# Layer 0's memory rows normed inside the query-key projection, and its memory keys split into two halves placed at different points of the program

## The chip, the cores and the metric

The kernel runs on one NeuronCore of a Trainium2 chip. The core has a matrix engine (PE, also TensorE), a vector engine (DVE), a scalar engine (ACT), a general engine (POOL) and a queue engine that issues transfers (SP). Each runs its own instruction list in the order in which it is written; they meet only at semaphores. The metric is the device time of one execution in microseconds (us), the median of several.

## The reference

One inference step of a two-layer encoder over 256 prompt tokens and 64 sample tokens, width 1024, 4 heads. Only layer 0 up to its cross-attention matters here:

```python
u = rmsnorm(x, g_mix)                       # 320 rows
q, k, v, o, ig, lf = mlstm_project(u, ...)  # u @ w_in: query-key (2048 columns), value, output gate, small gates
C_new = g_state * C + einsum('bshd,bshe->bhde', k * w_s, v)       # the new matrix memory ("state")
hn = ((h - mean(h)) * rsqrt(var(h) + EPS)) * g_head               # "head" norm, per head and row
x = x + (hn * sigmoid(o)) @ w_out                                 # the output projection ("out")
mn = rmsnorm(mem_prompt, g_mem)             # 256 memory rows, read from the input alone
k, v = mn @ w_k, mn @ w_v                   # memory keys (returned, and used next), memory values
x = x + cross_attend(rmsnorm(x, g_xattn), k, v, w_q, w_o)
```

After it come the expert mixer of layer 0 (most of the time), and layer 1 with the same parts. The memory rows and keys depend on the inputs alone, so they may be computed anywhere ahead of the cross-attention.

## The kernel before

All engines' programs are written out by hand; nothing is scheduled by a tool. A weight matrix is cut into chunks of 512 columns (2 MB), loaded by SP into the two halves of `w_ring`; the list `WEIGHTS` gives their order, and a chunk's load waits until the chunk two places ahead of it has been used up (`w_lo_ready`, line 510). Every weight is split into a high and a low part so that three matrix products give nearly full precision: ACT copies the high part into `w_split` (line 1236), another engine, mostly POOL, subtracts to get the low part (line 467), and PE multiplies. `w_split` holds four quarters, each used again as soon as PE is done with it, so ACT and POOL run less than one block ahead of PE.

A chunk is read by PE in one of two ways. In `feature_major` (the query-key projection `qk`, lines 819 to 821) a block is 128 columns, four quarters, 24 products; a chunk is four blocks. In `token_major` (`v`, `o`, `out`, the memory keys; lines 854, 851 and 859) a step is one of eight values of k, with two quarters; ACT's `upper_chunk` prepares a chunk in four groups of four quarters. Group 0 stands ahead in ACT's program (part 0), groups 1 to 3 follow (part 1), and other ACT work may be put behind each of them through the argument `behind`.

PE's results go through four PSUM banks in turn ("jobs" of the table `STAGES`): PE may write a job's bank only when the job four places earlier has been emptied by DVE or ACT.

The order on PE in layer 0 is: transposes of the normed rows (`mixn0`), `qk`, the small gates (line 874), `v`, `o`, the scores and head products, the prompt states (`statep`, line 954), the transposes of the gated heads (`yT`, line 963), the sample states (line 969), `out`, then the transposes of the memory rows (`memT0`, line 801), the memory keys in two chunks (`memk0`), the transposes of the normed x (`xn0`) and the rest of the attention.

Between `statep` and `yT`, ACT and DVE do the head norm: ACT takes the root of `sdev` (line 1307), DVE makes three small arrays, ACT scales the heads tile by tile (line 1312, four instructions a tile), DVE multiplies each by the gate (line 1743). ACT also copies the states out of their banks (`keep_state`, line 1302). The memory rows (`mem_prompt`, 1 MB) are loaded by SP late in the head products. ACT computes the squares of two tiles behind the `yT` copies (`mem_stats`, line 1210), DVE norms them (`memory_row`, line 1755) behind the sample states.

```python
            stage("qk", t_in["w_qk"])
            stage("vo", t_in["w_vo"])
            stage("out", t_in["w_out"])
```

These are SP's first loads of weights; the memory rows come after them.

Of the kernel before, what the change touches and what calls it, by code (L numbers as in the profile page):

```python
# [9 lines left out]
P = 128  # L10
# [43 lines left out]
    ("memT0", 4, 0), ("memk0", 4, 0),  # L54
    ("xn0", 6, 0), ("memkT0", 4, 0), ("xq0", 8, 0), ("sc0", 12, 0), ("memv0", 4, 0), ("av0", 16, 0), ("xo0", 6, 0),
# [3 lines left out]
    ("memT1", 4, 0), ("memk1", 4, 0),  # L59
# [24 lines left out]
def steps_at(b):  # L84
# [10 lines left out]
WEIGHTS = [("qk", 4), ("vo", 4), ("out", 2), ("memk0", 2), ("xq0", 2), ("memv0", 2), ("xo0", 2), ("pq0", 4),  # L95
           ("U0", 64), ("memk1", 2), ("xq1", 2), ("memv1", 2), ("xo1", 2), ("pq1", 4), ("U1", 64)]
# [144 lines left out]
def build(nc, t_in, t_out):  # L241
    with ExitStack() as ctx:
# [93 lines left out]
        mk = view(arena, 6656, 2, D)  # L336
# [3 lines left out]
        memxs = [view(arena, at, 2, D) for at in (2560, 17152)]  # L340
# [148 lines left out]
        def _(sp):  # L489
# [26 lines left out]
            stage("qk", t_in["w_qk"])  # L516
            stage("vo", t_in["w_vo"])
            stage("out", t_in["w_out"])
            for l in range(2):
                if l == 0:  # L520

                    sp.wait_ge(d_emptied, DJ["mix"] + 20)
                    sp.dma_start(memxs[0], t_in["mem_prompt"].rearrange("(b p) d -> p b d", p=P)).then_inc(mem_loaded, 16)
                chunk(f"memk{l}", 0, t_in["w_xk"][l][0])
# [5 lines left out]
                chunk(f"memk{l}", 1, t_in["w_xk"][l][1])  # L530
# [95 lines left out]
            sp.wait_ge(mem_stored, 64)  # L626
# [8 lines left out]
        def _(pool):  # L635
# [37 lines left out]
            for l in range(2):  # L673
# [10 lines left out]
                lower_group(pool, f"memk{l}", 0, 0)  # L684
                pool.wait_ge(d_emptied, DJ[f"memk{l}"] + 4)
                pool.dma_start(t_out["mem_k"][l].rearrange("(b p) d -> p b d", p=P), mk).then_inc(mem_stored, 16)
# [85 lines left out]
        def _(pe):  # L772
# [92 lines left out]

            pe.wait_ge(ident_loaded, 16)
            u_transposes("mixn0", 0)
            feature_major("qk", 4, "mixn0")
            pe.wait_ge(u32_ready, 1)
# [81 lines left out]
            for b in range(KD):  # L951
                bank = d_bank(DJ["statep"] + b)
                for t in range(2):
                    last = pe.matmul(bank[:, 0:VA], kw[:, t, b * P:(b + 1) * P], v_aug[:, t, b // 2, :], start=t == 0, stop=t == 1)
                last.then_inc(d_filled, 1)
            n = DJ["yT"]
# [17 lines left out]
            def memory(l):  # L974

                mt = ((0, P), (P, P))
                transposes(f"memT{l}", lambda t, rows, b: u[0:rows, t, b * P:(b + 1) * P], mt, 2 * l, mu_ready)
                for c in range(2):
                    token_major(f"memk{l}", f"memk{l}", c, mt, base=2 * c, parts=(mT_hi, mT_lo),
                                k_ready=lambda k: DJ[f"memT{l}"] + 3 + k // 4)  # L980

            def turn_memory_keys(l):

                pe.wait_ge(d_emptied, DJ[f"memk{l}"] + 4)
                for j in range(4):
                    bank = d_bank(DJ[f"memkT{l}"] + j)
                    for b in range(2):
                        for t in range(2):
                            last = pe.transpose(bank[:, b * MEM + t * P:b * MEM + (t + 1) * P],
                                                mk[:, t, (2 * j + b) * P:(2 * j + b + 1) * P], ident)  # L990
# [185 lines left out]
        def _(act):  # L1176
# [23 lines left out]
            def mem_stats(l):  # L1200
                if l == 0:
                    act.wait_ge(y_ready, 12)
# [4 lines left out]
                for t in range(2):  # L1207
                    if l and t:
                        act.wait_ge(pool_stored, 32)
                    step(act.activation(u[:, t, :], memxs[l][:, t, :], ACT.Square, accum_out=mss[:, t:t + 1]))  # L1210
                    act.activation(mstd[:, t:t + 1], mss[:, t:t + 1], ACT.Sqrt, bias=eps_c, scale=1.0 / D
                                   ).then_inc(mstd_ready, 1)
# [53 lines left out]
            upper("qk", 0, 1, 2, 3)  # L1266
            upper_chunk("vo", 0, 0)
            act.wait_ge(gate_abs, 1)
# [19 lines left out]
            upper_chunk("out", 0, 0)  # L1288
# [15 lines left out]
            for b in range(4):  # L1304
                keep_state(b)
            act.wait_ge(var_ready, 1)
            act.activation(sdev, sdev, ACT.Sqrt, bias=eps_c).then_inc(sdev_ready, 1)
            act.wait_ge(norm_ready, 1)
            for t, (off, rows) in enumerate(TILES):
# [4 lines left out]
                if t == 0:  # L1314
                    for b in range(4, KD):
                        keep_state(b)
# [30 lines left out]
            def memory(l):  # L1347
                upper_chunk(f"memk{l}", 0, 0)
                copy_transposes(f"memT{l}", ((0, P), (P, P)))
                upper_chunk(f"memk{l}", 0, 1)  # L1350
                upper_chunk(f"memk{l}", 1, 0)
                act.wait_ge(d_filled, DJ[f"memT{l}"] + 4)
                upper_chunk(f"memk{l}", 1, 1, lambda t: row_stats(f"xn{l}", t))
# [845 lines left out]
```

## Time and profile before

| | before |
|---|---|
| median of 3 runs | 2441.26 us (2435.92 to 2441.88) |
| the profiled execution's own time | 2443.15 us |
| its span, first to last instruction | 2441.3 us |
| PE busy | 2363.6 us, 97% of the span |
| DVE, ACT, POOL busy | 1497.8, 1279.5, 1449.9 us |
| mean granted TensorE clock | 0.987 of full |

The profile counts a span from the first to the last instruction; the execution's own time has about 2 us more around it. PE is busy nearly all of the span, so the time can fall only where PE waits, where its clock is granted at half, or where it gets less work. All that the change touches lies in the first 280 us, and in a few waits of layer 1.

### The profile page before, as it was taken

What the parts mean: (1) busy time and instruction counts of PE and PEld (TensorE: products, weight loads), DVE (VectorE), ACT (ScalarE), POOL (GpSimd) and SP (SyncE); (2) the same over time, 40 slices, a digit from 0 to 9 for tenths busy, and PEclk for the clock granted to TensorE, in tenths of its full rate; (3) what the DMA queues carried; (4) which work ended last, traced back from release to release, by engine and by line L of the source; (5) the groups of instructions that cost most, each with busy time, mean ns of one, the idle gap of its engine ahead of it and who ended that gap; (6) DMA issues with size and microseconds to landing.
All of it is one profiled execution on the core that took longest, in us unless ns stands there. A gap on an engine that the chain in (4) does not pass through costs nothing.

```text
span 2441.3 us, 43727 instructions
## 1 busy us (share of the span) xinstructions
PE 2363.6 (97%) x13862; PEld 2097.5 (86%) x13862; DVE 1497.8 (61%) x3045; ACT 1279.5 (52%) x2864; POOL 1449.9 (59%) x1800
## 2 busy tenths in 40 slices
PE   7999999999999999999999999999999999999998
PEld 7766878998989999888887777998999999888886
DVE  3244544897754432688886553898674431688886
ACT  4334544455765555454544544455775555545544
POOL 6633436688668888773210336689668888774210
PEclk9998999999999999999999999999999999999999
DMA  5323433244688886899997333243688886899994
GB/s 205 125 91 130 165 138 121 104 149 138 227 293 263 270 275 214 307 353 320 351 334 284 141 142 112 82 152 133 222 279 279 272 276 228 289 348 317 362 339 160
DMA packets 219860, 548.60 MB, mean 225 GB/s; under 512 B 49569, under 2 KB 135585, under 8 KB 194414
## 3 DMA queue, kind: packets, MB, share of 16 engines
q1 hardware_dynamic: 135790, 403.93, 48.2%
q0 software_dynamic: 31168, 116.22, 12.9%
q10 hardware_dynamic: 52800, 27.27, 3.9%
q8 instruction: 42, 0.69, 0.1%
q14 instruction: 60, 0.49, 0.1%
HBM read 478.81 MB, written 68.55 MB: 224 GB/s over the span
## 4 chain that ended last, share of the span: by engine, by line
PE 63%; POOL 13%; DVE 12%; issue 9%; ACT 2%; DMA 1%; POOLq 0%; SPq 0%; ACTq 0%; DVEq 0%
PE psum L1050 28%; POOL w_split L710 12%; PE psum L819 7%; PE psum L821 6%; PE psum L820 6%; PE psum L854 5%; PE psum L859 3%; PE psum L1107 2%; DVE arena L1874 1%; DVE arena L1912 1%; PE psum L1072 1%; PE psum L1005 1%; DVE arena L1914 1%; PE psum L1023 1%; DVE arena L1844 1%
## 5 line engine op out<-in xcount | busy, mean ns | idle before, releaser
L710 POOL TENSOR_TENSOR w_split<-w_ring,w_split 128x256 fp32r<-128x256 f32 x1152 | 891.5, 790 | 239.8 <-ACT w_split L1370 185.3
L819 PE MATMUL psum<-uT_split,w_split 128*128 128x320 f32 x2560 | 815.6, 319 | 23.8 <-POOL w_split L710 15.7
L821 PE MATMUL psum<-uT_split,w_split 128*128 128x320 f32 x2560 | 794.4, 310 | 0.0
L820 PE MATMUL psum<-uT_split,w_split 128*128 128x320 f32 x2560 | 794.2, 310 | 0.0
L1370 ACT ACTIVATE w_split<-w_ring 128x256 fp32r<-128x256 f32 x1152 | 472.9, 418 | 469.0 <-PE psum L821 441.2
L819 PEld LDWEIGHTS psum<-uT_split,w_split 128*128 128x128 f32 x2560 | 484.4, 189 | 44.2 <-POOL w_split L710 29.3
L1050 PE MATMUL psum<-v_hl,p_hl 128*128 128x512 f32 x2064 | 483.2, 389 | 2.0 <-DVE p_hl L2025 1.9
L820 PEld LDWEIGHTS psum<-uT_split,w_split 128*128 128x128 f32 x2560 | 485.1, 189 | 0.0
L821 PEld LDWEIGHTS psum<-uT_split,w_split 128*128 128x128 f32 x2560 | 484.2, 189 | 0.0
L1050 PEld LDWEIGHTS psum<-v_hl,p_hl 128*128 128x128 f32 x2064 | 386.8, 188 | 85.1 <-DVE p_hl L2025 3.3
L2019 DVE TENSOR_TENSOR arena<-arena 128x256 f32<-128x256 f32 x256 | 177.5, 730 | 339.7 <-ACT arena L1499 295.5
L467 POOL TENSOR_TENSOR w_split<-w_ring,w_split 128x256 fp32r<-128x256 f32 x328 | 240.6, 750 | 115.9 <-ACT w_split L1236 102.3
L1482 ACT ACTIVATE v_hl<-w_ring 128x1024 fp32r<-128x1024 f32 x172 | 182.3, 1060 | 228.4 <-PE psum L1050 203.8
L1236 ACT ACTIVATE w_split<-w_ring 128x256 fp32r (+1 forms) x416 | 157.7, 412 | 238.8 <-PE psum L859 167.9
L2030 DVE TENSOR_TENSOR v_hl<-w_ring,v_hl 128x1024 fp32r<-128x1024 f32 x172 | 211.7, 1231 | 100.3 <-ACT v_hl L1482 89.9
L1050 PE MATMUL psum<-uT_split 128*128 128x512 f32 x1008 | 242.2, 389 | 0.0
L1050 PEld LDWEIGHTS psum<-uT_split 128*128 128x128 f32 x1008 | 189.1, 188 | 39.5 <-DVE uT_split L2025 0.2
L745 POOL DMA_INDIRECT cst<-acts,cst x128 | 137.8, 1076 | 39.0 <-issue 39.0
L739 POOL DMA_INDIRECT w_ring<-peer_v,cst x64 | 78.5, 1226 | 118.5 <-DVE psum L1952 108.4
L1482 ACT ACTIVATE uT_split<-w_ring 128x1024 fp32r<-128x1024 f32 x84 | 89.0, 1060 | 112.0 <-PE psum L1050 96.6
L739 POOL DMA_INDIRECT arena<-peer_v,cst x64 | 66.3, 1035 | 120.6 <-DVE psum L1952 114.5
L2030 DVE TENSOR_TENSOR uT_split<-w_ring,uT_split 128x1024 fp32r<-128x1024 f32 x84 | 103.1, 1228 | 46.4 <-ACT uT_split L1482 46.3
(292 smaller groups left out, 2597.8 us busy)
## 6 DMA issues: line engine op xcount, KB each, us to landing
w_ring<-peer_u SPq DMA_DIRECT2D x128, 1024.0 KB, 5.1
w_ring<-peer_v SPq DMA_DIRECT2D x256, 512.0 KB, 5.4
arena<-gates SPq DMA_DIRECT2D x32, 1024.0 KB, 8.2
gates<-w_ring POOLq DMA_DIRECT2D x22, 1024.0 KB, 6.9
weighed<-arena ACTq DMA_DIRECT2D x36, 512.0 KB, 6.8
arena<-weighed SPq DMA_DIRECT2D x36, 512.0 KB, 7.1
w_ring<-w_pq SPq DMA_DIRECT2D x8, 2048.0 KB, 8.2
gates<-arena POOLq DMA_DIRECT2D x10, 1024.0 KB, 8.7
```

Source lines behind the costliest of these rows:

```text
L467: eng.tensor_tensor(dst, raw, chunk_quarter(name, local, i, q, 0)[1].bitcast(F32), ALU.subtract).then_inc(w_lo_ready, 1)
L710: pool.tensor_tensor(split_pair(q, 1), quarter(raw, m, q), split_pair(q, 0).bitcast(F32), ALU.subtract).then_inc(w_lo_ready, 1)
L739: pool.indirect_dma_start(out=row_slot[k % SLOTS], out_offset=None, in_=t_in["peer_v"].rearrange("l b p k d -> (l b p k) d"), in_offset=ba ...
L819: pe.matmul(bank[:, 0:TOK], hi, uT_hi[:, k, :], start=k == 0, stop=False)
L820: pe.matmul(bank[:, 0:TOK], hi, uT_lo[:, k, :], start=False, stop=False)
L821: last = pe.matmul(bank[:, 0:TOK], lo, uT_hi[:, k, :], start=False, stop=k == KD - 1)
L1050: last = pe.matmul(psum[:, 2 + 2 * t + n, :], lhs, vh[:, part, n * 512:(n + 1) * 512], start=False, stop=False, skip_group_check=True)
L1236: act.activation(dst, raw, ACT.Copy).then_inc(w_hi_ready, 1)
L1370: act.activation(split_pair(q, 0), quarter(raw, m, q), ACT.Copy).then_inc(w_hi_ready, 1)
L1482: act.activation(vhl[b % 3][:, 0, :], v_raw[b % 4], ACT.Copy).then_inc(vhi_ready, 1)
L2019: return dve.tensor_tensor(halves_of, halves_of, g_blocks[buffer][:, :, r // 2, :, r % 2], ALU.mult)
L2030: dve.tensor_tensor(vhl[b % 3][:, 1, :], v_raw[b % 4], vhl[b % 3][:, 0, :].bitcast(F32), ALU.subtract).then_inc(v_split, 1)
```

## The change

The memory rows of layer 0 are loaded behind the last `qk` chunk. ACT takes their squares behind the second and third group of `qk` chunk 2, DVE norms them in the last `qk` chunk, PE transposes them behind `qk`. The memory keys of layer 0 become two stages: `memka0` (columns 0 to 511) between `statep` and `yT`, `memkb0` (the rest) behind `out`. POOL makes the low parts of both in place of DVE. The head norm's three tiles are put on ACT behind the groups 1, 2 and 3 of `memka0`. The keys' output is stored by two transfers a layer and the first half lies in another buffer. Layer 1 keeps its order under new names.

```diff
 STAGES = [
-    ("mixn0", 6, 0), ("qk", 16, 0), ("gates", 2, 0), ("v", 6, 0), ("cols", 1, 0), ("rb", 4, 0),
-    ("o", 0, 6), ("sel", 1, 0), ("qkt", 12, 0), ("ktok", 6, 0), ("mix", 20, 0), ("statep", 8, 0), ("yT", 6, 0),
+    ("mixn0", 6, 0), ("qk", 16, 0), ("memT0", 4, 0), ("gates", 2, 0), ("v", 6, 0), ("cols", 1, 0), ("rb", 4, 0),
+    ("o", 0, 6), ("sel", 1, 0), ("qkt", 12, 0), ("ktok", 6, 0), ("mix", 20, 0), ("statep", 8, 0), ("memka0", 2, 0), ("yT", 6, 0),
...
-WEIGHTS = [("qk", 4), ("vo", 4), ("out", 2), ("memk0", 2), ("xq0", 2), ("memv0", 2), ("xo0", 2), ("pq0", 4),
+WEIGHTS = [("qk", 4), ("vo", 4), ("memka0", 1), ("out", 2), ("memkb0", 1), ("xq0", 2), ("memv0", 2), ("xo0", 2), ("pq0", 4),
...
             stage("qk", t_in["w_qk"])
+            sp.dma_start(memxs[0], t_in["mem_prompt"].rearrange("(b p) d -> p b d", p=P)).then_inc(mem_loaded, 16)
             stage("vo", t_in["w_vo"])
+            chunk("memka0", 0, t_in["w_xk"][0][0])
             stage("out", t_in["w_out"])
...
             gain_load(1)
+            gain_load(2)
             for name, c in [("qk", 2), ("qk", 3)] + [("vo", c) for c in range(4)]:
                 lower_chunk(name, c)
-            gain_load(2)
+            lower_chunk("memka0", 0)
             lower_group(pool, "out", 0, 0)
...
-            upper("qk", 0, 1, 2, 3)
+            upper("qk", 0, 1)
+            upper_chunk("qk", 2, 0)
+            upper_chunk("qk", 2, 1, lambda t: mem_row_stats(0, t) if t < 2 else None)
+            upper("qk", 3)
             upper_chunk("vo", 0, 0)
+            copy_transposes("memT0", ((0, P), (P, P)))
...
-            for b in range(4):
+            for b in range(KD):
                 keep_state(b)
-            act.wait_ge(var_ready, 1)
-            act.activation(sdev, sdev, ACT.Sqrt, bias=eps_c).then_inc(sdev_ready, 1)
-            act.wait_ge(norm_ready, 1)
-            for t, (off, rows) in enumerate(TILES):
+
+            def finish_heads(t):
+                if t == 0:
+                    act.wait_ge(var_ready, 1)
+                    act.activation(sdev, sdev, ACT.Sqrt, bias=eps_c).then_inc(sdev_ready, 1)
+                    act.wait_ge(norm_ready, 1)
+                rows = TILES[t][1]
                 for h in range(H):
                     y = hn[0:rows, t, h, 0:DH]
                     act.activation(y, y, ACT.Identity, bias=nmean[0:rows, t, h:h + 1], scale=srec[0:rows, t, h:h + 1]
                                    ).then_inc(z_ready, 1)
-                if t == 0:
-                    for b in range(4, KD):
-                        keep_state(b)
+
+            upper_chunk("memka0", 0, 1, finish_heads)
+            upper_chunk("out", 0, 0)
             copy_transposes("yT", TILES)
```

Where the instructions stand now is shown by each engine's program, taken from the compiled kernels. First ACT in the query-key projection. Before, a chunk's twelve copies of groups 1 to 3 are a loop (lines 1247 and 1236), and nothing stands between the chunks 2 and 3:

```order
L1247 ISA
L1236 ISA
L1236 ACTIVATE w_split<-w_ring 128x256
L1247 REGISTER_ALU
L1247 COMPARE_AND_BRANCH
L1236 ACTIVATE w_split<-w_ring 128x256 x4
```

In the changed kernel chunk 2 is written out (line 1249 is the copy to `w_split`), with the two rows of squares and roots (lines 1223 and 1224) in it:

```order
L1249 ACTIVATE w_split<-w_ring 128x256 x8
L1223 ACTIVATE arena,small<-arena 128x1024
L1224 ACTIVATE small<-small 128x1
L1249 ACTIVATE w_split<-w_ring 128x256 x4
L1223 ACTIVATE arena,small<-arena 128x1024
L1224 ACTIVATE small<-small 128x1
L1249 ACTIVATE w_split<-w_ring 128x256 x8
```

The first eight copies are chunk 2's groups 0 and 1; line 1223 reads the loaded memory rows, and the last eight are group 3 and group 0 of the next chunk.

Second, ACT around the head norm. Before, from the first copies of states (line 1302) to the copies of the transposed heads (line 1198) and the memory rows' squares (line 1210):

```order
L1302 ACTIVATE arena<-psum 128x257 x4
L1307 ACT_TABLE_LOAD
L1307 ACTIVATE arena<-arena,small 128x12
L1312 ACTIVATE arena<-arena 128x256 x4
L1302 ACTIVATE arena<-psum 128x257 x4
L1312 ACTIVATE arena<-arena 128x256 x4
L1312 ACTIVATE arena<-arena 64x256 x4
L1198 ACTIVATE uT_split<-psum 128x4x128 x4
L1198 ACTIVATE p_hl<-psum 128x4x64 x2
L1210 ACTIVATE arena,small<-arena 128x1024
```

In the changed kernel (1319 keeps the states, 1249 copies weights, 1327 and 1332 are the head norm, 1212 the transposed heads):

```order
L1319 ACTIVATE arena<-psum 128x257 x8
L1249 ACTIVATE w_split<-w_ring 128x256 x4
L1327 ACT_TABLE_LOAD
L1327 ACTIVATE arena<-arena,small 128x12
L1332 ACTIVATE arena<-arena 128x256 x4
L1249 ACTIVATE w_split<-w_ring 128x256 x4
L1332 ACTIVATE arena<-arena 128x256 x4
L1249 ACTIVATE w_split<-w_ring 128x256 x4
L1332 ACTIVATE arena<-arena 64x256 x4
L1249 ACTIVATE w_split<-w_ring 128x256 x4
L1212 ACTIVATE uT_split<-psum 128x4x128 x4
L1212 ACTIVATE p_hl<-psum 128x4x64 x2
```

The root now stands behind all eight copies of states and behind group 1 of `memka0`; each tile of heads stands ahead of the next group of weights, and the first group of `out` stands ahead of the transposed heads.

Third, SP's queue, before and then in the changed kernel (one row is one or more 2 MB chunks, `mem_prompt` is the memory rows):

```order
L510 DMA w_ring<-w_qk 128x4096 x4
L510 DMA w_ring<-w_vo 128x4096 x4
L510 DMA w_ring<-w_out 128x4096 x2
L523 DMA arena<-mem_prompt 128x2x1024
L510 DMA w_ring<-w_xk 128x4096
```

```order
L509 DMA w_ring<-w_qk 128x4096 x4
L516 DMA arena<-mem_prompt 128x2x1024
L509 DMA w_ring<-w_vo 128x4096 x4
L509 DMA w_ring<-w_xk 128x4096
L509 DMA w_ring<-w_out 128x4096 x2
```

The rows' load has moved ahead of four chunks of `w_vo`, directly behind the fourth of `w_qk`, and the first chunk of `w_xk` has moved ahead of `w_out`.

## Rows read from the trace of the kernel before

**Rows 1.** The page, busy time, share of the span and instructions.

```profile
PE 2363.6 (97%) x13862; PEld 2097.5 (86%) x13862; DVE 1497.8 (61%) x3045; ACT 1279.5 (52%) x2864; POOL 1449.9 (59%) x1800
```

**Rows 2.** Windows: length, busy us of PE, PEld, DVE, ACT, POOL, then clock, DMA, GB/s.

```profile
196.35:212.94 16.59, 11.32 (x42) 8.59 (x41) 11.51 (x25) 12.06 (x27) 0.00 (x0) 0.65 0.00 1
212.94:245.22 32.28, 32.28 (x130) 24.92 (x130) 6.04 (x10) 10.89 (x30) 24.76 (x36) 0.91 0.66 216
249.54:272.64 23.10, 22.54 (x97) 17.87 (x98) 15.08 (x37) 14.51 (x39) 0.00 (x0) 1.00 0.40 143
```

**Rows 3.** Timeline of PE, states to out: start, length, instruction, idle before it.

```profile
189.15 7.20 PE L954 MATMUL psum<-arena 128*128 128x257 f32 x32
198.22 1.09 PE L963 MATMUL psum<-cst,arena 128*128 128x128 f32 x8 [1.86 <-DVE arena L1743]
201.88 1.97 PE L963 MATMUL psum<-cst,arena 128*128 128x128 f32 x8 [2.57 <-DVE arena L1743]
...
205.79 7.22 PE L969 MATMUL psum<-arena 64*128 64x257 f32 x16
212.94 2.07 PE L854 MATMUL psum<-w_split,uT_split 128*128 128x512 f32 x4
```

**Rows 4.** Timeline of PE, the transposes between out and the memory keys.

```profile
245.22 1.80 PE L801 MATMUL psum<-cst,arena 128*128 128x128 f32 x12
247.62 0.66 PE L801 MATMUL psum<-cst,arena 128*128 128x128 f32 x4 [0.60 <-DVE x_sb L1584]
```

**Rows 5.** Timeline of ACT, the head norm.

```profile
193.33 1.28 ACT L1307 ACT_TABLE_LOAD   x1
...
195.63 2.08 ACT L1312 ACTIVATE arena<-arena 128x256 f32<-128x256 f32 x4 [0.70 <-DVE arena L1737]
```

**Rows 6.** Timeline of DVE, the first sample state's bank.

```profile
207.05 0.48 DVE L1760 SCALAR_TENSOR_TENSOR arena<-arena,psum 128x257 f32<-128x257 f32 x1
```

**Rows 7.** Tile w_ring, 48 to 56 us: the load's length, first and last start.

```profile
L510 SPq DMA_DIRECT2D w_ring<-w_qk x1: 327/327/327, 48.5 to 48.5; - x1
```

**Rows 8.** Transfers: KB each and us from issue to landing, three windows.

```profile
w_ring<-w_qk SPq DMA_DIRECT2D x1, 2048.0 KB, 8.6
arena<-state_Cn POOLq DMA_DIRECT2D x1, 1028.0 KB, 10.9
...
gain_rows<-gains POOLq DMA_DIRECT2D x1, 512.0 KB, 11.2
...
arena<-mem_prompt SPq DMA_DIRECT2D x1, 1024.0 KB, 4.9
```

**Rows 9.** Window while those transfers run, columns as in Rows 2.

```profile
55.00:57.10 2.10, 2.10 (x16) 2.10 (x15) 0.15 (x1) 0.90 (x3) 1.69 (x4) 1.00 0.99 387
```

**Rows 10.** Timeline of ACT: the copy that follows group 1 of chunk 2.

```profile
55.52 0.42 ACT L1236 ACTIVATE w_split<-w_ring 128x256 fp32r x1 [0.46 <-PE psum L821]
```

**Rows 11.** Timeline of ACT: squares and roots of the two memory tiles.

```profile
206.20 1.05 ACT L1210 ACTIVATE arena<-arena 128x1024 f32<-128x1024 f32 x1
...
207.57 1.04 ACT L1210 ACTIVATE arena<-arena 128x1024 f32<-128x1024 f32 x1
```

**Rows 12.** Timeline of POOL: issue of a gain row, two subtractions.

```profile
49.35 0.56 POOL L644 DMA_DIRECT2D gain_rows<-gains  x1
49.92 1.44 POOL L467 TENSOR_TENSOR w_split<-w_ring,w_split 128x256 fp32r<-128x256 f32 x2
```

**Rows 13.** Timeline of PE: the two places where it resumes after idling.

```profile
143.43 2.08 PE L854 MATMUL psum<-w_split,uT_split 128*128 128x512 f32 x4 [2.26 <-ACT arena L1260]
...
390.52 4.78 PE L801 MATMUL psum<-cst,arena 128*128 128x128 f32 x24 [3.63 <-DVE arena L1566]
```

**Rows 14.** Windows of 1 us behind those two places, columns as in Rows 2.

```profile
145.00:146.00 1.00, 1.00 (x4) 0.76 (x3) 1.00 (x3) 0.99 (x3) 0.00 (x0) 0.50 0.28 115
147.00:148.00 1.00, 1.00 (x6) 0.72 (x5) 0.00 (x0) 1.00 (x4) 0.00 (x0) 1.00 0.00 0
...
399.00:400.00 1.00, 1.00 (x8) 1.00 (x7) 0.00 (x0) 0.25 (x1) 0.54 (x1) 0.81 0.00 0
```

More of the change, by code:

```diff
@@ L864, in token_major, with turn_memory, memory_keys @@
                         last.then_inc(quarter_used, 2)
+            MT = ((0, P), (P, P))
+            def turn_memory(l):
+                transposes(f"memT{l}", lambda t, rows, b: u[0:rows, t, b * P:(b + 1) * P], MT, 2 * l, mu_ready)
+            def memory_keys(half, l):
+                token_major(f"memk{half}{l}", f"memk{half}{l}", 0, MT, parts=(mT_hi, mT_lo),
+                            k_ready=lambda k: DJ[f"memT{l}"] + 3 + k // 4)
             pe.wait_ge(ident_loaded, 16)
@@ L974, in memory @@
             def memory(l):
[L976 to L980, printed above, removed]
+                if l:
+                    turn_memory(1)
+                    memory_keys("a", 1)
+                memory_keys("b", l)
             def turn_memory_keys(l):
-                pe.wait_ge(d_emptied, DJ[f"memk{l}"] + 4)
+                pe.wait_ge(d_emptied, DJ[f"memkb{l}"] + 2)
                 for j in range(4):
@@ L1206, in mem_stats @@
                 act.wait_ge(mem_loaded, 16 * (l + 1))
[L1207 to L1212, printed above, removed]
+                if l and t:
+                    act.wait_ge(pool_stored, 32)
+                step(act.activation(u[:, t, :], memxs[l][:, t, :], ACT.Square, accum_out=mss[:, t:t + 1]))
+                act.activation(mstd[:, t:t + 1], mss[:, t:t + 1], ACT.Sqrt, bias=eps_c, scale=1.0 / D
+                               ).then_inc(mstd_ready, 1)
             def upper_chunk(name, local, part, behind=None):
@@ L1287, in _ @@
             upper_chunk("vo", 3, 1)
-            upper_chunk("out", 0, 0)
+            upper_chunk("memka0", 0, 0)
             output_gate(1)
@@ L1534, in _ @@
                                        psum[:, DBANKS[n % 4], :].rearrange("p (b c) -> p b c", c=P), ACT.Copy).then_inc(d_emptied, 1)
-                    mem_stats(1)
+                    for t in range(2):
+                        mem_row_stats(1, t)
                 memory(l)
@@ L1600, in _ @@
             dve.tensor_copy(s_both[:, :, NS:], uT_lo[:, :, NP_:]).then_inc(samples_paired, 1)
-            with dve.Fori(0, 2) as i:
+            for i in range(2):
                 for m in range(8):
-                    bank = full(DJ["qk"] + m, i, 8)
+                    bank = full(DJ["qk"] + 8 * i + m)
                     dve.tensor_copy(view(arena, 0, 2, KD, TOK)[:, i, m, :], bank[:, 0:TOK]).then_inc(d_emptied, 1)
+                    if i == 1 and m in (4, 5):
+                        memory_row(0, m - 4)
+            empty_transposes("memT0", ((0, P), (P, P)))
             dve.wait_ge(mix_loaded, 64)
@@ L1743, in _ @@
                     dve.tensor_tensor(y, y, u[0:rows, t, h * DH:(h + 1) * DH], ALU.mult).then_inc(y_ready, 1)
[L1744 to L1756 removed]
+            for t in range(2):
+                dve.tensor_copy(mk[0][:, t, :], full(DJ["memka0"] + t)).then_inc(d_emptied, 1)
             empty_transposes("yT", TILES)
```

100 lines of the change are left out of this document (51 added, 49 removed).

## The prediction, made before the changed kernel was run

> **What bounds the kernel now.** I read the page first: PE is busy 2363.6 of 2441.3 us [rows 1]. All but some 78 us is PE at work, so the change can win only PE's waits, PE's half clock or PE work. It removes no product. I then read windows over the stretch that it touches [rows 2], the timelines of PE, ACT and DVE there [rows 3 to 6], and last the transfers near the new places.
>
> The stretch begins when PE has made the prompt states, at 189.15 + 7.20 = 196.35 us [rows 3]. PE then waits 1.86 and 2.57 us for the gated heads (and once more, shorter); from there to `out` pass 16.59 us with PE busy 11.32, at a mean clock of 0.65 [rows 2]. The half clock is seen in the states: 32 products of 257 columns took 7.20 us, then 16 took 7.22 us [rows 3]. `out` takes 32.28 us at 0.91 [rows 2]. At the full clock it would be about 32.28 x 0.91 = 29.4 us; so the half clock costs it 2.9. Behind `out`, PE turns the memory rows: from 245.22 to 249.54 us, 4.32 us, of which 2.46 are transposes (1.80 + 0.66) and 1.86 waits [rows 2, 4]. The memory keys take 23.10 us, 16 steps of 1.44, with 22.54 busy [rows 2]. From 196.35 to 272.64 us pass 76.3 us.
>
> **Part 1: the transposes move.** The 16 transposes of the memory rows now stand behind `qk`, where ACT and DVE have little else: they cost about 2.3 us there (16 at the rate of the 2.46 us, without the break between). At the old place all 4.32 us fall away. ACT's copies and DVE's subtractions of four banks run beside them and beside the small gates; nothing waits if they take as long as they do now.
>
> **Part 2: the memory rows are read before they can be there.** SP issues the last `qk` chunk at 48.5 us [rows 7], when chunk 1 has been used up, and only then the memory rows. ACT wants them behind group 1 of chunk 2. In the trace of before the next copy (group 2) starts at 55.52 us [rows 10]. The rows must land within 7 us of their issue to be free. Alone, the same transfer took 4.9 us, but here it stands in the queue behind 2048 KB that took 8.6 us, so until 57.1, beside 1028 KB of POOL's that took 10.9 and 512 KB that took 11.2 [rows 8]; the moved gain row is another 512 KB. Once they run, all together move at 387 GB/s [rows 9]. Lower bound of landing: the rows' 1.05 MB at the whole of that rate behind the chunk, 57.1 + 2.7 = 59.8 us. Upper bound: in the trace of before the last of the three transfers landed at 49.35 + 11.2 = 60.6 [rows 8, 12]; 1.57 MB more (the rows and the gain row) at 387 GB/s makes the last of all land at 64.7. If they share evenly with POOL's transfers from 57.1 on, it is 57.1 + 5.4 = 62.5. I take 61.5, between the two bounds and nearer to sharing.
>
> The wait stands in ACT's program with all later weight copies behind it, and POOL and PE behind those. ACT is only three quarters of a block ahead: group 2's first copy at 55.52 is used by PE at 58.1 (three quarters of 0.88 us later, the pitch of a quarter: 0.42 + 0.46 [rows 10]). After landing come the square and root, 1.37 us a tile [rows 11], the copy 0.42 and the subtraction some 0.72 [rows 12]. PE waits until 61.5 + 2.5 = 64.0, so 5.9 us (4.2 to 9.1). The second tile's 1.37 us falls in a time when PE has its next block and hides. The gain row's issue, 0.56 us on POOL [rows 12], would stall it, but falls into the longer wait.
>
> In this trace PE's clock is granted at half after such idling: it resumed at 143.43 after 2.26 us idle, is at 0.50 at 145 and back before 147; it resumed at 390.52 after 3.63 us, and is back within the slice 399 to 400 [rows 13, 14]. So 3.5 to 9 us at half (1.2 instead of 2.4 GHz), half of it lost: 1.7 to 4.5. These are dense products, as in the first case; I take 5 us, so 2.5 lost.
>
> **Part 3: half of the keys in the head gap.** Counted from 196.35. PE's steps 0 and 1 take until 2.8; ACT's group 1 follows them (3.5). Only now come the table load and the root, 1.28 + 0.3 [rows 5], DVE's small arrays 0.7 (the idle time in [rows 5]) and the first tile's 2.08: 7.9. ACT's next two copies make it 8.6. PE has finished steps 2 and 3 at 5.7: it waits 2.9 us. So the gap is filled by four steps and then opens again, because the norm is queued behind ACT's group 1 and the weights behind the norm. Steps 4 and 5 run to 11.8, ACT's second tile to 11.4, its group 3 to 12.8, steps 6 and 7 to 15.3, the third tile to 14.9. Then group 0 of `out` (1.45) is ahead of the heads' transposes: ACT reaches them at 16.4, DVE empties six banks at about 0.65, then the states at 0.48 each [rows 6], and `out` can start when four of these are empty: about 22.8. Before it was 16.59, without the 11.5 us of half of the keys. At the full clock this part is worth 16.6 + 11.5 - 22.8 = 5.3 us. `out` gains the 2.9 of the half clock, less about 0.6 in which POOL issues the state stores ahead of its second group. The boundary gives back 4.3, and POOL instead of DVE under `memkb0` some 0.4 of the 0.56 idle. In sum 12.3 us at the full clock.
>
> But waits of 2.9 us and then of some 3 us around the transposes are as long as those after which the clock fell [rows 13]. If it falls once in each (3.5 to 5 us at half), steps 4 and 5 become 2 us longer and states and `out` 2.5: I take off 4.5 (0 to 10), leaving 7.8.
>
> The Trainium skill bears on part 2. In "DMA: Bandwidth & Descriptors", section "Queues, rings and completion order", it says that a DMA engine takes turns between the queues that have work, packet by packet. By this the rows would share evenly with POOL's transfers, and by the page's fit (2.0 us plus bytes over 436 GB/s, section "Anatomy of one DMA") an estimate for all five transfers is 2.0 + 12.0 = 14.0 us, a landing near 63: 1.5 us more than my value. The trace agrees that they share: the smaller transfers of POOL's queue landed later than the 2 MB of SP's [rows 8].
>
> **Part 4: the rest.** The weights' order changes with the stages; each chunk is still loaded two chunks ahead, and one chunk of 8.6 us [rows 8] is issued at least 11 us before use: hidden; if that cover went, 1 to 2 us. The store of the keys is two POOL issues, one more of about the 0.56 us [rows 12] a layer, ahead of the low parts of the query weights. PE is then busy with the keys' transposes (about 2 us), which hide it; without them 0.6 each. Norming x hides under 11.5 us of `memkb0` as it does now under the second chunk. DVE's 1.3 us for each memory tile lies in waits.
>
> **Sum.** +2.3 (transposes) + 5.9 (wait) + 2.5 (clock after it) - 7.8 = +2.9 us. Against the profiled execution, 2443.15 us, that is 2446.0; this execution is 1.9 above the median, so the median goes from 2441.3 to about 2444. A measurement of this kernel can tell about 0.3% (7.3 us) from no change: 2434 to 2448.6.
>
> **Rivals.** *A, forecast*: the wait for the memory rows eats what the filled gap gives: 2444, between 2439 and 2449; 0.58. *B, the half clock holds* (slower): as before the change, PE resumes at half clock with step 4 and does not get it back through transposes and 64-row states, until `out` is under way. Steps 4 to 7 cost 4.5 more, the states 3 more, `out` 2.9: 10.4 instead of 4.5, so +8.8, 2450. It decides from about 14 us of half clock on. For it: that is what the 0.65 and the two equal rows of products show now [rows 2, 3]. Against it: dense products now stand between. 0.20. *C, the memory rows are no wait* (faster): if they landed before 55 us, the 5.9 and 2.5 vanish: 2.3 - 7.8 = -5.5, and with the full clock in the head gap -10, 2431. Against it is the queue [rows 7, 8]. 0.09. *D, short wait and good clock*: landing at 59.8, 1.7 of clock, 12.3 won: 2.3 + 4.2 + 1.7 - 12.3 = -4.1, 2437. 0.13.
>
> **Numbers.** The predicted time is A's. The range takes A and D and the near part of B, 2436 to 2451. Faster by over 0.3%: C's half with a good clock and the edge of D, 0.10. Slower: most of B and A's edge, 0.20. Same 0.70.
>
> **What would show it.** Right: ACT stands still for 4 to 8 us behind group 1 of `qk` chunk 2, until a transfer of mem_prompt lands 11 to 16 us after its issue, and PE's clock is 0.5 behind it; PE waits near 3 us between steps 3 and 4 of `memka0`, for ACT; `out` follows directly on `memkb0` without a wait. Wrong: a landing before 55 us, or PE at full clock from the states to `out`, would make it faster; a low clock for over 14 us there makes it slower.

## The result, and the profile after

The changed kernel takes 2446.40 us, the median of 12 runs (2442.27 to 2460.63), beside 2440.47 for 12 runs of the kernel before (2435.63 to 2443.93). The ratio is 1.0032, with a 95% interval of 1.0020 to 1.0044: some 6 to 8 us slower. The profiled executions differ by less: 2445.98 us now, 2443.15 before.

**The page.** PE's own work has hardly changed [rows 1], so the loss is waiting:

```profile
PE 2361.4 (97%) x13862; PEld 2094.5 (86%) x13862; DVE 1486.3 (61%) x3017; ACT 1279.1 (52%) x2864; POOL 1478.5 (60%) x1830
```

**The memory rows.** PE's timeline in the query-key projection has a hole of 6.92 us, and before it, at 51.05, a stall of 0.71 us where the kernel before had one of 0.18. Behind `qk` stand the sixteen transposes:

```profile
51.05 0.42 PE L823 MATMUL psum<-uT_split,w_split 128*128 128x320 f32 x1 [0.71 <-POOL w_split L466]
...
65.27 0.63 PE L823 MATMUL psum<-uT_split,w_split 128*128 128x320 f32 x1 [6.92 <-POOL w_split L466]
...
89.67 1.91 PE L805 MATMUL psum<-cst,arena 128*128 128x128 f32 x16
91.77 8.77 PE L888 MATMUL psum<-shared,arena 128*4 128x320 f32 x32 [0.20 <-DVE v_hl L1594]
```

PE's row names POOL, but POOL waited for ACT, and ACT's timeline has the origin: the squares wait 7.24 us for the transfer of the memory rows, and the next copy of a weight stands behind them.

```profile
62.53 1.06 ACT L1223 ACTIVATE arena<-arena 128x1024 f32<-128x1024 f32 x1 [7.24 <-DMA arena<-mem_prompt]
63.91 1.32 ACT L1249 ACTIVATE w_split<-w_ring 128x256 fp32r<-128x256 f32 x4
```

The transfers of that time, with KB and us from issue to landing. Issued at 48.7 us, the 1 MB of memory rows lands at 62.5, so it took 13.8 where it took 4.9 at its old place [rows 8]:

```profile
w_ring<-w_qk SPq DMA_DIRECT2D x1, 2048.0 KB, 8.7
arena<-state_Cn POOLq DMA_DIRECT2D x1, 1028.0 KB, 12.9
arena<-mem_prompt SPq DMA_DIRECT2D x1, 1024.0 KB, 13.8
gain_rows<-gains POOLq DMA_DIRECT2D x2, 512.0 KB, 14.3
```

Windows of 1 us behind the hole, columns as in Rows 2: the granted clock is 0.50 when PE resumes and full again from 72 on.

```profile
66.00:67.00 1.00, 1.00 (x5) 1.00 (x5) 0.00 (x0) 0.57 (x3) 1.00 (x2) 0.50 0.00 0
71.00:72.00 1.00, 1.00 (x7) 1.00 (x7) 0.18 (x1) 0.19 (x1) 0.73 (x1) 0.83 0.00 0
72.00:73.00 1.00, 1.00 (x9) 1.00 (x8) 0.31 (x1) 0.48 (x2) 0.59 (x1) 1.00 0.00 0
```

**The head norm.** PE's timeline from the states to the second half of the keys. Where two waits of 1.86 and 2.57 us stood [rows 3], four steps of `memka0` now run, and then comes one wait of 3.01:

```profile
201.93 7.20 PE L968 MATMUL psum<-arena 128*128 128x257 f32 x32
...
217.78 1.76 PE L858 MATMUL psum<-w_split,v_hl 128*128 128x512 f32 x4 [3.01 <-ACT w_split L1249]
...
225.29 3.35 PE L978 MATMUL psum<-cst,arena 128*128 128x128 f32 x24
228.77 3.90 PE L984 MATMUL psum<-arena 64*128 64x257 f32 x16
232.60 1.20 PE L858 MATMUL psum<-w_split,uT_split 128*128 128x512 f32 x4
...
262.82 1.22 PE L858 MATMUL psum<-w_split,v_hl 128*128 128x512 f32 x4
...
270.93 0.73 PE L863 MATMUL psum<-w_split,v_hl 128*128 128x512 f32 x2 [1.00 <-POOL w_split L466]
...
273.29 0.73 PE L863 MATMUL psum<-w_split,v_hl 128*128 128x512 f32 x2 [0.69 <-POOL w_split L466]
...
276.73 1.03 PE L805 MATMUL psum<-cst,arena 128*128 128x128 f32 x8
```

Windows of the three stages, columns as in Rows 2:

```profile
209.13:232.60 23.47, 19.97 (x88) 14.67 (x87) 13.61 (x30) 15.92 (x37) 12.00 (x16) 0.93 0.24 89
232.60:262.82 30.22, 30.05 (x129) 23.05 (x129) 3.43 (x7) 10.89 (x30) 24.54 (x35) 1.00 0.69 233
262.82:276.73 13.91, 12.22 (x49) 8.29 (x48) 5.72 (x10) 9.56 (x25) 12.55 (x16) 1.00 0.44 177
```

The head stretch takes 23.47 us rather than 16.59, but holds half of the keys; its mean clock is 0.93 rather than 0.65, and `out` runs at the full clock, in 30.22 us rather than 32.28 [rows 2]. `memkb0` follows without a gap. So PE ends `statep` 12.8 us later than before (209.13 less 196.35), and ends the keys 4.1 us later (276.73 less 272.64): 8.7 us have come back there. The whole span is 2.9 us longer (2444.2 less 2441.3); the other 1.2 us come back later.

**A third wait** stands in PE's timeline above: two steps of `memkb0` wait 1.00 and 0.69 us for POOL. By itself `memkb0` takes 13.91 us; the whole keys took 23.10 [rows 2]. POOL's timeline has the reason; here the first of four subtractions, and then the third and fourth together:

```profile
268.61 1.59 POOL L466 TENSOR_TENSOR w_split<-w_ring,w_split 128x256 fp32r<-128x256 f32 x1 [0.53 <-ACT w_split L1249]
...
270.83 2.40 POOL L466 TENSOR_TENSOR w_split<-w_ring,w_split 128x256 fp32r<-128x256 f32 x2
```

A subtraction takes 0.72 us elsewhere [rows 12]; one of these took 1.59, and two took 2.40. DVE's timeline shows what ran beside them, the row norms of x:

```profile
268.32 1.28 DVE L1587 SCALAR_TENSOR_TENSOR arena<-x_sb,small,gain_rows 128x1024 f32<-128x1024 f32 x1
...
271.30 1.35 DVE L1587 SCALAR_TENSOR_TENSOR arena<-x_sb,small,gain_rows 128x1024 f32<-128x1024 f32 x1
```

The first norm ends at 269.60, and POOL's slow subtraction 0.60 us behind that, as if it had begun only about then; the second norm ends at 272.65, and the fourth subtraction at 273.23, 0.58 behind it. The Trainium skill has a rule for it: in "SBUF — State Buffer", section "Who interferes with whom", a DVE instruction with two inputs in SBUF and a GpSimd instruction that reads SBUF exclude each other, and the later one waits for the whole of the other. The rows agree: each slow subtraction ends about one subtraction's time behind a norm. e5 below shows what running the two side by side costs; that the SBUF access is the reason rests on these rows and the rule.

### The profile page after: what moved, and what is told of

Read it like the earlier page. It is cut to its first block, busy times and chain, and to the rows that moved or that the text cites. A ratio compares the mean times of both kernels' runs of the same rounds, so it can differ in the third digit from the quotient of the medians.

```text
span 2444.2 us, 43687 instructions
## 1 busy us (share of the span) xinstructions
PE 2361.4 (97%) x13862; PEld 2094.5 (86%) x13862; DVE 1486.3 (61%) x3017; ACT 1279.1 (52%) x2864; POOL 1478.5 (60%) x1830
## 4 chain that ended last, share of the span: by engine, by line
PE 68%; DVE 12%; POOL 10%; issue 7%; ACT 1%; DMA 1%; POOLq 0%; SPq 0%; ACTq 0%; DVEq 0%
PE psum L1064 29%; POOL w_split L714 9%; PE psum L823 8%; PE psum L825 7%; PE psum L824 7%; PE psum L858 5%; PE psum L863 3%; PE psum L1121 2%; DVE arena L1896 1%; DVE arena L1934 1%; PE psum L1086 1%; PE psum L1019 1%; DVE arena L1936 1%; PE psum L1037 1%; DVE arena L1866 1%
## 5 line engine op out<-in xcount | busy, mean ns | idle before, releaser
L714 POOL TENSOR_TENSOR w_split<-w_ring,w_split 128x256 fp32r<-128x256 f32 x1152 | 892.2, 791 | 238.2 <-ACT w_split L1391 185.5
L466 POOL TENSOR_TENSOR w_split<-w_ring,w_split 128x256 fp32r<-128x256 f32 x356 | 264.0, 759 | 165.4 <-ACT w_split L1249 154.1
```

The costliest lines, as they stand in the source:

```text
L466: eng.tensor_tensor(dst, raw, chunk_quarter(name, local, i, q, 0)[1].bitcast(F32), ALU.subtract).then_inc(w_lo_ready, 1)
L714: pool.tensor_tensor(split_pair(q, 1), quarter(raw, m, q), split_pair(q, 0).bitcast(F32), ALU.subtract).then_inc(w_lo_ready, 1)
```

## The experiments

Eight kernels ran, in two sittings, each beside runs of the kernel before on the same chip: the first four with 35 (median 2440.0), the last four with 32 (2441.1). The changed kernel's twelve runs were taken earlier, beside twelve of the kernel before (2440.47); so it is compared with e1 to e8 by ratio as well as by median.

| kernel | median us (runs) | ratio to before, 95% | profiled span, its clock |
|---|---|---|---|
| changed kernel | 2446.40 (12) | 1.0032 (1.0020 to 1.0044) | 2444.2, 0.989 |
| e1_rows_early | 2438.59 (12) | 0.9992 (0.9982 to 1.0001) | 2442.5, 0.988 |
| e2_pool_queue_clear | 2446.27 (10) | 1.0022 (1.0012 to 1.0033) | 2444.4, 0.989 |
| e3_rows_only | 2442.72 (12) | 1.0008 (0.9996 to 1.0021) | 2445.2, 0.988 |
| e4_norm_first | 2436.16 (12) | 0.9983 (0.9972 to 0.9994) | 2430.9, 0.992 |
| e5_dve_lows | 2437.97 (11) | 0.9986 (0.9977 to 0.9995) | 2436.7, 0.990 |
| e6_all | 2435.80 (11) | 0.9982 (0.9973 to 0.9991) | 2434.0, 0.989 |
| e7_out_group_late | 2434.70 (10) | 0.9979 (0.9966 to 0.9991) | 2430.7, 0.993 |
| e8_squares_late | 2438.95 (11) | 0.9995 (0.9986 to 1.0004) | 2434.1, 0.991 |

The theory was that the loss is the wait for the memory rows. The rivals: that it comes from new waits and a held half clock around the head norm, or from POOL in place of DVE.

### e1_rows_early: the changed kernel with the rows loaded two chunks earlier

```diff
-            stage("qk", t_in["w_qk"])
+            chunk("qk", 0, t_in["w_qk"][0])
+            chunk("qk", 1, t_in["w_qk"][1])
             sp.dma_start(memxs[0], t_in["mem_prompt"].rearrange("(b p) d -> p b d", p=P)).then_inc(mem_loaded, 16)
+            chunk("qk", 2, t_in["w_qk"][2])
+            chunk("qk", 3, t_in["w_qk"][3])
```

> The changed kernel with one edit: the memory rows' load stands on SP's queue behind query-key chunk 1 in place of chunk 3, so it is issued near 15 us. Theory (the wait for this load is the loss): ACT's 7.24 us in front of the first square vanish, with them PE's 6.92 us and the 6.4 us of products at half clock behind it (3.2 lost), so some 10 us less than the changed kernel, about 7 us less than before (ratio near 0.997 by the profiles, up to 0.9985 by the medians). Rival (the loss lies in the head stretch or under the second half of the keys): ACT's wait vanishes, but the time falls by less than 3 us.

Ratio 0.9992: the loss is gone, with nothing else touched. ACT's timeline has the squares with no idle time ahead of them, and PE's waits (total us, times, longest) keep only short ones at this line:

```profile
56.13 1.04 ACT L1226 ACTIVATE arena<-arena 128x1024 f32<-128x1024 f32 x1
```

```profile
PE psum L826 <- POOL w_split L466: 4.7, 4, 1.8
```

In the changed kernel that last row is:

```profile
PE psum L823 <- POOL w_split L466: 11.6, 5, 6.9
```

The profiles show what the edit gives. From the end of the short stall (0.70 and 0.71 us, in both) to the transposes of the memory rows, PE takes 28.7 us rather than 38.6 (80.72 less 51.99; 89.67 less 51.05):

```profile
80.72 1.91 PE L808 MATMUL psum<-cst,arena 128*128 128x128 f32 x16
```

That is 9.9 us less, the 6.9 of the wait and about 3 of half clock behind it. The ratios differ by 0.0040, or 9.8 us, the medians by 7.8. The ratio fell short of the 0.997 to 0.9985 that was expected. The waits of 3.03 and 0.99 us in the head norm and in `memkb0` are still there, so they are not the loss.

### e2_pool_queue_clear: the changed kernel, POOL's loads moved behind its third chunk

```diff
             lower_chunk("qk", 1)
-            pool.dma_start(C_aug, t_in["state_Cn"].rearrange("(b p) e -> p b e", p=P)).then_inc(mix_loaded, 16)
-            gain_load(1)
             gain_load(2)
-            for name, c in [("qk", 2), ("qk", 3)] + [("vo", c) for c in range(4)]:
+            lower_chunk("qk", 2)
+            pool.dma_start(C_aug, t_in["state_Cn"].rearrange("(b p) e -> p b e", p=P)).then_inc(mix_loaded, 16)
+            gain_load(1)
+            for name, c in [("qk", 3)] + [("vo", c) for c in range(4)]:
```

> The changed kernel, but POOL's load of the sample state and of the head's gain row are issued behind its low parts of query-key chunk 2, so that only one gain row (512 KB) shares the transfer engines with the last query-key chunk and the memory rows. If sharing with POOL's queue made the landing late: it lands near 10.5 to 11 us after its issue in place of 13.8, and PE's wait falls from 6.92 to about 4 us, the time by 3. If only the chunk ahead on SP's own queue counts: still 13 to 14 us, no change.

The rows' transfer, and ACT's wait for it:

```profile
arena<-mem_prompt SPq DMA_DIRECT2D x1, 1024.0 KB, 11.7
```

```profile
60.38 1.06 ACT L1224 ACTIVATE arena<-arena 128x1024 f32<-128x1024 f32 x1 [6.11 <-DMA arena<-mem_prompt]
```

PE's wait behind it:

```profile
63.11 0.64 PE L824 MATMUL psum<-uT_split,w_split 128*128 128x320 f32 x1 [5.78 <-POOL w_split L466]
```

With 1.5 MB of POOL's traffic out of the way it lands 2.1 us sooner (11.7, not 13.8): that much of its lateness was sharing. The rest, 11.7 beside 4.9 at the old place, is the 2 MB ahead of it in its own queue and the one gain row that still shares; this run does not part the two. ACT's wait fell by 1.1 only, since ACT also came sooner (54.27 rather than 55.29): the stall of 0.71 us is gone with the loads' issue. PE's wait is 5.78 us, not 6.92, and PE is at the transposes 2.35 us sooner (87.32 rather than 89.67). So the effect is there but smaller than expected (a wait of about 4, 3 us of time). The ratio is 0.0010 lower, or 2.4 us, with intervals that overlap: by time alone the two kernels cannot be told apart.

### e8_squares_late: the load unmoved, its reader later

```diff
-            upper_chunk("qk", 2, 0)
-            upper_chunk("qk", 2, 1, lambda t: mem_row_stats(0, t) if t < 2 else None)
-            upper("qk", 3)
+            upper("qk", 2)
+            upper_chunk("qk", 3, 0)
+            upper_chunk("qk", 3, 1, lambda t: mem_row_stats(0, t) if t < 2 else None)
...
-                    if i == 1 and m in (4, 5):
-                        memory_row(0, m - 4)
+                    if i == 1 and m in (5, 6):
+                        memory_row(0, m - 5)
```

> The changed kernel with its load of the memory rows where it is (behind query-key chunk 3), but the squares behind groups 1 and 2 of chunk 3 in place of chunk 2, 14 us later than now, and DVE's norms one block later. Theory (the loss is the wait of ACT for this load, wherever the load stands): no wait for mem_prompt, and the same time as with the early load within 1 us, 7 to 8 us less than the changed kernel. Rival (the load itself, by what it takes from the last query-key chunk, costs): a wait for that chunk or for the rows remains, and less than 4 us are won.

The transfer is as late as in the changed kernel, but nobody waits for it; the squares stand at 69.17 us with no idle time ahead:

```profile
arena<-mem_prompt SPq DMA_DIRECT2D x1, 1024.0 KB, 14.3
```

```profile
69.17 1.04 ACT L1223 ACTIVATE arena<-arena 128x1024 f32<-128x1024 f32 x1
```

Ratio 0.9995, or 9.0 us below the changed kernel by ratio and 7.5 by median; e1 has 9.8 and 7.8. As expected, the two are within 1 us of each other (2438.95 and 2438.59). So two edits that share nothing but the wait's removal give the same: it is the wait, and not the place of the load.

### e3_rows_only: e1 with the keys whole again behind `out`

```diff
-WEIGHTS = [("qk", 4), ("vo", 4), ("memka0", 1), ("out", 2), ("memkb0", 1), ("xq0", 2), ("memv0", 2), ("xo0", 2), ("pq0", 4),
+WEIGHTS = [("qk", 4), ("vo", 4), ("out", 2), ("memka0", 1), ("memkb0", 1), ("xq0", 2), ("memv0", 2), ("xo0", 2), ("pq0", 4),
...
-            memory_keys("a", 0)
...
-            upper_chunk("memka0", 0, 1, finish_heads)
-            upper_chunk("out", 0, 0)
+            finish_heads(0)
+            for b in range(4, KD):
+                keep_state(b)
+            finish_heads(1)
+            finish_heads(2)
```

> The rows normed and turned in the query-key projection (load behind chunk 1, as in the run with that one edit), but both halves of the keys behind out and the head norm in the order of before; POOL makes the low parts of both halves. It tells what the split of the keys is worth. Theory: the gap before the heads' transposes and the half clock from there into out come back as before (states at 0.45 us a product, out 32 us), the boundary behind out stays gapless. Against before: 4.3 - 2.1 of transposes = 2.2 won, 2 us lost where POOL and DVE work together under the keys, so within 1 us of before; and 5 to 7 us slower than the early rows with the split keys. Rival: the split is worth nothing (its waits take what it fills): then it is as fast as that kernel.

Ratio 1.0008, median 4.1 us above e1: so much, not the 5 to 7 us that were expected, is the split of the keys worth. By the profiles it is 4.7: from the end of `statep` to the end of the keys pass 75.00 us, and 70.26 in e1. PE's timeline has the old waits back, and the sample states at the half clock as before [rows 3]:

```profile
203.81 1.09 PE L980 MATMUL psum<-cst,arena 128*128 128x128 f32 x8 [1.87 <-DVE arena L1784]
207.47 1.97 PE L980 MATMUL psum<-cst,arena 128*128 128x128 f32 x8 [2.58 <-DVE arena L1784]
...
211.38 7.22 PE L986 MATMUL psum<-arena 64*128 64x257 f32 x16
```

The interval and that of e1 overlap, though the two kernels ran in one sitting: the trace shows the gain more surely than the times.

### e4_norm_first: e1 with the head norm ahead of the weights on ACT

```diff
-            for b in range(KD):
+            for b in range(4):
                 keep_state(b)
+            act.wait_ge(var_ready, 1)
+            act.activation(sdev, sdev, ACT.Sqrt, bias=eps_c).then_inc(sdev_ready, 1)
+            for b in range(4, 6):
+                keep_state(b)
+            act.wait_ge(norm_ready, 1)
...
-            upper_chunk("memka0", 0, 1, finish_heads)
+            finish_heads(0)
+            for b in range(6, KD):
+                keep_state(b)
+            upper_chunk("memka0", 0, 1, lambda i: finish_heads(i + 1) if i < 2 else None)
```

> The early rows, and in the head stretch the root of the variances right behind four copies of states and the first tile of heads ahead of group 1 of the first keys, so that tiles 1 and 2 stand behind groups 1 and 2. Theory (PE's 3.01 us between steps 3 and 4 is ACT's norm standing ahead of the weights): the wait falls to under 1 us, the clock stays full through steps 4 and 5, and the time falls by 3 to 5 us against the early rows alone. Rival (the end of the stretch is set by the six banks of transposes and the eight states behind them): the wait moves to an earlier step or to the transposes, and less than 1.5 us is won.

PE's waits at that line, over the first 300 us, fall from 3.3 to 1.1 us:

```profile
PE psum L861 <- ACT w_split L1252: 1.1, 2, 0.9
```

The wait between steps 3 and 4 is gone altogether: the 0.9 that is left stands in `o`, ahead of the edited stretch. The clock is not full, however: in the sample states it falls to half, and they take 5.94 us where they took 3.90 in the changed kernel and 5.07 in e1.

```profile
150.26 1.65 PE L861 MATMUL psum<-w_split,uT_split 128*128 128x512 f32 x6 [0.89 <-ACT w_split L1252]
...
214.74 5.94 PE L987 MATMUL psum<-arena 64*128 64x257 f32 x16
```

From the end of `statep` to the end of the keys pass 67.48 us rather than 70.26, 2.8 less. The median is 2.4 us below e1, with intervals that overlap: less than the 3 to 5 us expected, more than the rival's 1.5. The two profiled spans differ by far more, 11.6 us, and that is not the edit: both programs are alike up to 190 us, and yet the windows of 120 to 135 us, here of e1 and then of e4, differ in clock, and `o` resumes 3.4 us earlier in e4 (145.41 rather than 148.78):

```profile
120.00:135.00 15.00, 14.47 (x50) 9.41 (x50) 11.29 (x39) 2.90 (x8) 5.96 (x9) 0.77 0.37 140
```

```profile
120.00:135.00 15.00, 14.47 (x65) 9.96 (x64) 10.83 (x39) 4.09 (x12) 8.00 (x12) 1.00 0.38 141
```

### e5_dve_lows: e1 with three of the four groups of `memkb0` given back to DVE

```diff
                 if l == 0:
-                    lower_chunk("memkb0", 0)
+                    lower_group(pool, "memkb0", 0, 0)
...
+                if l == 0:
+                    dve.wait_ge(w_lo_ready, SPLIT["memkb0", 0][0] + 4)
                 for i in range(1, 4):
-                    if l:
-                        lower_group(dve, "memkb1", 0, i)
+                    lower_group(dve, f"memkb{l}", 0, i)
```

> The early rows, and the low parts of groups 1 to 3 of the second half of the keys made by DVE again, between its norms of x, as before the change; POOL makes only group 0. In the changed kernel POOL's subtraction takes 852 ns beside DVE's row norms in place of 738 ns, and PE waits 1.00 and 0.69 us for it. Theory (POOL is slowed while DVE norms rows of 1024): the second half of the keys takes under 12 us in place of 13.9, both waits go, and the time falls by 2 us against the early rows alone. Rival (whoever subtracts is late because ACT's copies are late behind the squares of x): waits of the same size stay, now for DVE.

Windows of `memkb0` in e1 and then in e5, columns as in Rows 2:

```profile
258.10:272.01 13.91, 12.23 (x49) 8.29 (x48) 5.73 (x10) 9.55 (x25) 12.53 (x16) 1.00 0.44 177
```

```profile
253.42:265.69 12.27, 11.71 (x49) 8.70 (x48) 9.61 (x22) 9.46 (x25) 2.08 (x3) 1.00 0.54 208
```

The waits of 1.00 and 0.69 us are gone and `memkb0` is 1.64 us shorter; under 12 us was expected, and it is 12.27. The rival's waits did not come: DVE makes PE wait 0.4 us once. The ratio fell from 0.9992 to 0.9986, which is 1.5 us and within both intervals: the trace shows the gain, the times alone do not.

### e6_all and e7_out_group_late

The first is e1 with the edits of e4 and e5. The second moves one line more:

```diff
-            upper_chunk("out", 0, 0)
             copy_transposes("yT", TILES)
+            upper_chunk("out", 0, 0)
```

> The early rows, the norm's root and first tile ahead of group 1 of the first keys, and DVE's low parts in the second half, together. If the three gains are of separate waits they add: 2 us less than with the early rows and the norm first, some 7 us less than before (ratio 0.997). If the clock gives and takes away by where each wait falls, the ratio is between 0.998 and 1.

> All three edits, and the first group of out behind the six copies of transposed heads on ACT, where the changed kernel has it ahead of them. Theory (these 1.32 us of copies stand ahead of the banks that the states wait for): the sample states end 1 to 1.4 us earlier and out begins as much earlier, 1 us won. Rival (the eight states and DVE's 0.41 us for each set the end, or out's own first group is now late): no change or 1 us lost.

Both beat the kernel before and the changed one: 0.9982 and 0.9979. They are not told apart from each other, nor from e4 with 0.9983. So the times do not show that the gains add, as e6 supposed (0.997); its profile does show e5's 1.7 us on top of e4 (65.79 us from the end of `statep` to the end of the keys, rather than 67.48). In the profile of e7 the head stretch is 20.48 us rather than 23.47, at the full clock throughout:

```profile
197.74:218.22 20.48, 19.25 (x89) 13.29 (x88) 14.89 (x27) 13.91 (x35) 12.22 (x16) 1.00 0.28 102
```

That does not bear out e7's theory. Counted from the end of `statep`, its sample states begin only 0.16 us earlier than in e6 (16.58 rather than 16.74 us); the rest of its lead there is clock, since in e6 they take 5.70 us and in e7 3.90. e7's row:

```profile
214.32 3.90 PE L987 MATMUL psum<-arena 64*128 64x257 f32 x16
```

e7 has the lowest median, 11.7 us below that of the changed kernel, and is 5 us faster than the kernel before (0.0021 of 2441.1); by these runs e6 and e4 are as good.

## Where the prediction was right, and which sizes were off

The forecast was 2444.0 (2436 to 2451), within 0.3% of before; it came out at 2446.4, inside the range, and slower by 0.32%, at the edge of that bound. Rival A's mechanism was right: the wait for the memory rows eats what the filled gap gives. e1 and e8 show the first half of it (7.5 to 7.8 us by medians, 9.0 to 9.8 by ratios), e3 the second (about 4).

**Part 1, the transposes.** Foretold 2.3 us; PE passes from 89.67 to 91.77, 2.1. Right.

**Part 2, the wait.** Place, releaser and queue were right. The landing was put at 61.5 and came at 62.5, at the point where even sharing had put it. The estimate from the Trainium skill's page "DMA: Bandwidth & Descriptors" (near 63) agrees with that landing; the page fits its figure on the GpSimd path, though, and about three fifths of these bytes went by SP's queue. PE's wait was 6.92, not 5.9: 1.0 for the landing. The gain row's issue on POOL was said to fall into the longer wait; it did not, it came 7 us ahead of it, and the stall at that place grew from 0.18 to 0.71. The clock behind the wait cost about 3: PE is 10.6 us late at the transposes (89.67 less 79.09, where `qk` ended before), 7.5 of it by those two. Foretold 2.5. In sum 12.8 instead of 10.7.

**Part 3, the keys in the head gap.** The wait of 2.9 us between steps 3 and 4 was 3.01. The stretch was to end at 22.8 at the full clock and ended at 23.47, with the clock low behind that wait and full again soon, as windows of 1 us show (columns as in Rows 2; 219 to 221 us are at 0.50):

```profile
218.00:219.00 1.00, 1.00 (x4) 0.69 (x4) 0.23 (x1) 1.00 (x3) 1.00 (x3) 0.55 0.00 0
...
221.00:222.00 1.00, 1.00 (x5) 0.77 (x4) 0.30 (x1) 0.15 (x1) 0.96 (x2) 0.74 0.00 0
222.00:223.00 1.00, 1.00 (x6) 0.83 (x5) 0.00 (x0) 0.61 (x2) 0.58 (x1) 1.00 0.00 0
```

That is 1.7 us lost over these 4 us (0.45 + 0.50 + 0.50 + 0.26), and in this execution a second fall did not come. The 4.5 us taken off for the clock were 2.8 too many here, and without the 1.7 the stretch is 21.8, not 22.8. Rival B, the half clock held, did not happen.

The second fall did come in the profiles of e1, e2 and e8, whose head stretch is that of the changed kernel; e5's has none there. Here are the sample states of e2, and its window from the end of `statep` to the end of the keys, with that of the changed kernel last:

```profile
225.83 5.15 PE L985 MATMUL psum<-arena 64*128 64x257 f32 x16
```

```profile
206.33:276.52 70.19, 65.06 (x265) 48.13 (x264) 22.93 (x45) 36.36 (x92) 49.00 (x66) 0.93 0.47 165
```

```profile
209.13:276.73 67.60, 62.24 (x264) 46.01 (x264) 22.76 (x45) 36.37 (x92) 49.10 (x66) 0.97 0.48 171
```

Those three take 70.2 us here, 2.6 more than the changed kernel. With the 1.7 that makes about 4.3, so the forecast's two falls and its 4.5 us are right for some executions and too many for others. Which are the commoner in the plain runs, no run shows.

**The step that failed** is this one of part 3: "POOL instead of DVE under `memkb0` some 0.4 of the 0.56 idle", and with it, in part 4, "Norming x hides under 11.5 us of `memkb0` as it does now". They do not run beside each other freely: beside a row norm on DVE POOL's subtraction is held back, PE waits 1.69 us, and `memkb0` takes 13.91 us where 11.1 were foretold. e5 undoes it and has 1.64 us back; the other 1.1 us are not explained. Late part in all: 8.7 won where 7.8 were foretold. The 2.8 lost in `memkb0` and 0.2 in `out` nearly cancel with the 2.8 of clock and the 1.0 of the stretch, which is luck; with the second fall it would be 6.1 won.

**The sum and the median.** For the profiled pair the sum was +2.9 us and the spans differ by +2.9. That is luck: the front lost 2.1 more than foretold (12.8, not 10.7), the late part won 0.9 more (8.7, not 7.8), and 1.2 came back behind the keys. The last is no gain of the change: far behind it the kernel before ran at half clock for some 3.4 us, about 1.7 us lost, and the changed one did not (1.00 in its windows from 586 to 598 us). Windows of the kernel before, columns as in Rows 2:

```profile
590.00:592.00 2.00, 2.00 (x12) 2.00 (x11) 1.96 (x8) 0.42 (x1) 0.07 (x1) 0.63 0.81 324
592.00:594.00 2.00, 2.00 (x9) 2.00 (x9) 1.93 (x3) 0.42 (x1) 1.20 (x2) 0.51 0.43 176
```

By medians the difference is +5.9. The missing 3.1 us lie in which executions were profiled: that of the kernel before took 2.7 us more than its median of twelve, that of the changed kernel 0.4 less than its own. The forecast took 1.9 off its sum, as if the changed kernel's median lay as far below its profile; that step made it some 2.3 us too low.

Times go with the mean clock. In 67 further runs of the kernel before its median is 0.989, where the profile had 0.987, and the runs took on average 2443.4 us at 0.987 (9 runs) and 2440.2 at 0.989 (23 runs), or 1.6 us for 0.001. The changed kernel's profile has 0.989, which is its median too. At equal clock the changed kernel is about 6 us slower (2446.7 against 2440.2 at 0.989; 2444.2 against 2438.5 at 0.990), though these runs were not taken side by side. The half clock of the old head gap, which the forecast counted as won, does not look like a trait of that one profile: e3, with the old order there, has the same 7.22 us of sample states. What did is open but for the 1.7 us at 590. Why three of the changed kernel's twelve runs had a clock of 0.982 to 0.986, and took 2452.8 to 2460.6 us, is open too: none of them was profiled.

## What to carry to other kernels

A load that is moved earlier in a program is not moved earlier in time if it stands behind a gated transfer of its own queue: look for the issue of the one ahead, and put the load ahead of that one or its first reader a chunk later. Work that fills a gap only shifts it while the late step is queued behind the filler on another engine: put the late step first. Take a gain of clock from one profile only after its mean clock has been set beside that of the plain runs, and after a second profile of the same order has shown it too.

## What the runs showed of the hardware

- DVE's row norm (1.28 us, two inputs in SBUF) and POOL's subtraction of 0.72 us did not run freely side by side: one subtraction took 1.59 us beside it and ended 0.60 us behind the norm's end.
- The granted clock of one and the same piece of program differs between executions: 0.77 and 1.00 over 120 to 135 us, with `o` 3.4 us apart at 145. Behind one and the same order of the head stretch the sample states took 3.90 us in two profiles (the changed kernel, e5) and 5.07 to 5.15 in three (e1, e2, e8).
- A transfer of 1 MB took 4.9, 10.0 (e1), 11.7, 13.8 and 14.3 us from issue to landing, by what else was under way.
